# In-projection of a hybrid attention and RG-LRU layer: first block of x in halves, gelu moved into the recurrence, key rotation and diagonals moved between engines

### What is the reference?

```python
def reference(x, p, ...):                     # BATCH 4, SEQ 4096, D_MODEL 1024
    hn = rms_norm(h, mix_norm)
    z = hn @ w_in                             # 1024 -> 1792
    q, k, v, xr, xg = split(z, [512, 640, 768, 1280])
    q = rms_norm(q per head of 64, q_norm);  k = rms_norm(k, k_norm)
    q = axial_rope(q, ...);  k = axial_rope(k, ...)
    y_attn = block_attention(q, k, v)         # 8 query heads, 2 key heads
    xc = depthwise_conv(xr, width 4) + conv_b
    hr = bidirectional_rglru(xc, ...)
    y_lru = hr * gelu(xg)
    h = h + concat(rms_norm(y_attn), rms_norm(y_lru)) @ w_out
    ...                                       # MLP, gated embedding, final norm
```

### What was edited?

Block 0 of x is loaded by two transfers of four row groups each, with a semaphore each; the weight loads from the fourth on wait for the first, and ScalarE squares each half as it arrives. Block 1's squares move from the middle of tiles 2 and 3 on ScalarE to behind their statistics. The four gelu passes leave their place ahead of tile 16 and stand ahead of the recurrence's first gate; block 4's groups are computed one per tile like those of blocks 5 to 7. For tiles 16 to 31 the rotation's sine product and sum are done by VectorE. ScalarE writes the low parts of the diagonals at tiles 24, 26, 28 and 30, VectorE the high parts at tiles 25, 27, 29 and 31.

```diff
--- before.py
+++ after.py
@@ -373,7 +374,7 @@
             for c in range(8):
                 if c == 3:
 
-                    e.wait_ge(d_xT[0], 16)
+                    e.wait_ge(d_x0[0], 16)
                 e.dma_start(out=wsq[c].full(), in_=w_in_v[:, c, 0:768]).then_inc(d_wsq[c], 16)
             tabs(0)
             for c in range(8):
@@ -434,7 +435,9 @@
             def square(out, in_):
                 return e.tensor_tensor(out=out, in0=in_, in1=in_, op=ALU.mult)
 
-            x_load(0)
+            for half in range(2):
+                e.dma_start(out=xT[0].v(2048 * half, [[512, 4], [1, 512]]),
+                            in_=xT_v[:, 4 * half:4 * half + 4, 0:512]).then_inc(d_x0[half], 16)
             q.on(e.memset(identf.full(), 0.0))
             e.memset(ones.full(), 1.0)
             e.memset(onef.full(), 1.0)
@@ -452,7 +455,7 @@
 
             def squares(blk):
 
-                e.wait_ge(d_xT[blk % 3], 16 * (blk // 3 + 1))
+                e.wait_ge(d_xT[blk % 3], 16 * ((blk - 1) // 3 + 1))
                 e.wait_ge(s_ssq, blk)
                 for c in range(4, 8):
                     i_ = square(sqx.c(c * 512, (c + 1) * 512), xT[blk % 3].c(c * 512, (c + 1) * 512))
@@ -489,7 +492,8 @@
                 blk, i = t // 4, t % 4
                 if 4 <= blk < 7 and i == 1:
                     squares(blk + 1)
-                rotate(t)
+                if own(blk):
+                    rotate(t)
                 if t == 1:
                     x_load(2)
                 if t == 3:
@@ -649,8 +653,11 @@
             def qkv(t):
                 blk, i = t // 4, t % 4
                 x_, b0 = xT[blk % 3], (t % 2) * 2
-                if i == 0:
-                    e.wait_ge(d_xT[blk % 3], 16 * (blk // 3 + 1))
+                if t == 0:
+                    e.wait_ge(d_x0[0], 16)
+                    e.wait_ge(d_x0[1], 16)
+                elif i == 0:
+                    e.wait_ge(d_xT[blk % 3], 16 * ((blk - 1) // 3 + 1))
                 if t >= 2:
 
                     e.wait_ge(s_vx, t - 1)
@@ -684,10 +691,6 @@
             for t in range(4, 32):
                 blk, i = t // 4, t % 4
                 n = fm_before(blk)
-                if t == 16:
-
-                    for j in range(4):
-                        fm_group(blk, j, n + j)
                 qkv(t)
                 if i == 0:
                     cols(blk)
@@ -696,8 +699,7 @@
                     qk_transpose(t - 2)
                     fm_group(blk, 2 * i + 1, n + 2 * i + 1)
                 else:
-                    if blk > 4:
-                        fm_group(blk, i, n + i)
+                    fm_group(blk, i, n + i)
                     qk_transpose(t - 2)
                 if blk < 7 and i == 3:
                     ssq(blk + 1)
@@ -830,7 +832,8 @@
             def conv(n):
                 cc, p = n // 4, 3 - n % 4
 
-                e.wait_ge(s_dg, 2 * cc + 2)
+                e.wait_ge(s_dg, cc + 1)
+                e.wait_ge(s_dgl, cc + 1)
                 for half in range(2):
                     for k in range(10):
                         o = p * 1024 + half * 512 + k // 2
@@ -921,10 +924,11 @@
 
 
             def squares(blk, half):
-                if half == 0:
-                    e.wait_ge(d_xT[blk % 3], 16 * (blk // 3 + 1))
-                    if blk:
-                        e.wait_ge(s_ssq, blk)
+                if blk == 0:
+                    e.wait_ge(d_x0[half], 16)
+                elif half == 0:
+                    e.wait_ge(d_xT[blk % 3], 16 * ((blk - 1) // 3 + 1))
+                    e.wait_ge(s_ssq, blk)
                 for c in range(4 * half, 4 * half + 4):
                     i_ = act(sqx.c(c * 512, (c + 1) * 512), xT[blk % 3].c(c * 512, (c + 1) * 512), AF.Square)
                 if half or blk >= 5:
@@ -957,7 +961,7 @@
 
                     e.wait_ge(s_qr, t - 1)
                 act(sqb[k].c(so, 640), PS(b0, 0, [[1, 640 - so]]), AF.Square).then_inc(s_sq, 1)
-                if blk < 4 and i >= 2:
+                if 1 <= blk < 4 and i >= 2:
                     squares(blk + 1, i - 2)
                 elif 4 <= blk < 7 and i == 1:
                     squares(blk + 1, 0)
@@ -982,7 +986,6 @@
                 table("gelu")
                 for cc in range(4):
                     act(GX[cc].full(), GX[cc].full(), AF.Gelu).then_inc(s_gelu, 1)
-                table("ln")
 
             squares(0, 0)
             squares(0, 1)
@@ -991,10 +994,19 @@
                 act(winq.c(c * 768, (c + 1) * 768), wsq[c].full(), AF.Copy, scale=prm.c(P_MIX + c, P_MIX + c + 1)).then_inc(s_winq, 1)
             logs(0)
             columns(0)
+            def diagonals(cc):
+
+                if cc == 0:
+                    e.wait_ge(s_fm, fm_before(6))
+                    e.wait_ge(s_qkv, 24)
+                    e.wait_ge(s_const, 1)
+                    e.wait_ge(s_msc, 1)
+                for k in range(5 * cc, 5 * cc + 5):
+                    i_ = act(dg.c((2 * k + 1) * 128, (2 * k + 2) * 128), identf.full(), AF.Copy, scale=misc.c(M_TLO + k, M_TLO + k + 1))
+                i_.then_inc(s_dgl, 1)
+
             for t in range(32):
                 blk, i = t // 4, t % 4
-                if t == 16:
-                    gelu()
                 if i == 0 and t:
                     columns(blk)
                 part1(t)
@@ -1004,10 +1016,15 @@
                         e.wait_ge(d_wsg[c], 16)
                         act(winf.c(c * 1024 + 512, c * 1024 + 1024), wsg[c].full(), AF.Copy,
                             scale=prm.c(P_MIX + c, P_MIX + c + 1)).then_inc(s_wing, 1)
+                if blk == 0 and i >= 2:
+                    part2(t - 2)
+                    squares(1, i - 2)
                 if blk < 7 and i == 3:
                     logs(blk + 1)
-                if t >= 2:
+                if t >= 4:
                     part2(t - 2)
+                if t >= 24 and t % 2 == 0:
+                    diagonals((t - 24) // 2)
             part2(30)
             part2(31)
 
@@ -1053,6 +1070,8 @@
                     if k + 2 < ROOTS:
                         n.append(square(g + k + 2))
 
+
+            gelu()
 
             e.wait_ge(s_msc, 1)
             for g in range(24):
@@ -1255,8 +1274,22 @@
                 if o:
                     tt(sq_.v(0, [[256, 2], [32, 8], [1, 32]]), qn.v(0, [[256, 2], [32, 8], [1, 32]]),
                        GCq[sl].v(i * 64, [[32, 2], [0, 8], [1, 32]]), ALU.mult)
-                tt(sq_.v(512, [[64, 2], [32, 2], [1, 32]]), qn.v(512, [[64, 2], [32, 2], [1, 32]]),
-                   GCk[sl].v(i * 64, [[32, 2], [0, 2], [1, 32]]), ALU.mult).then_inc(s_cp, 1)
+                i_ = tt(sq_.v(512, [[64, 2], [32, 2], [1, 32]]), qn.v(512, [[64, 2], [32, 2], [1, 32]]),
+                        GCk[sl].v(i * 64, [[32, 2], [0, 2], [1, 32]]), ALU.mult)
+                if o:
+
+                    i_.then_inc(s_cp, 1)
+                    return
+                t2, qr = t2b[k], qrb[t % 3]
+
+                e.wait_ge(s_qr, max(t - 1, 16))
+                n_ = q.on(tt(t2.v(512, [[64, 2], [32, 2], [1, 32]]), qn.v(576, [[-64, 2], [32, 2], [1, 32]]),
+                             GSk[sl].v(i * 64, [[32, 2], [0, 2], [1, 32]]), ALU.mult))
+
+                e.wait_ge(s_qt, t - 2)
+                e.wait_ge(q.sem, n_)
+                tt(qr.v(512, [[32, 2], [64, 2], [1, 32]]), sq_.v(512, [[64, 2], [32, 2], [1, 32]]),
+                   t2.v(512, [[64, 2], [32, 2], [1, 32]]), ALU.add).then_inc(s_qr, 1)
 
             def fm_out(blk, j, n):
                 e.wait_ge(s_fm, n + 1)
@@ -1270,14 +1303,13 @@
                 dst = XR[j].c(2 + blk * 512, 2 + (blk + 1) * 512) if j < 4 else GX[j - 4].c(blk * 512, (blk + 1) * 512)
                 tt(dst, PS(4 + n % 2, 0, [[1, 512]]), sb[blk % 2].full(), ALU.mult).then_inc(s_fme, 1)
 
-            def diagonals(cc, lo):
+            def diagonals(cc):
 
                 e.wait_ge(s_fm, fm_before(6))
                 e.wait_ge(s_qkv, 24)
                 e.wait_ge(s_const, 1)
-                at = M_TLO if lo else M_THI
                 for k in range(5 * cc, 5 * cc + 5):
-                    i_ = ts(dg.c((2 * k + lo) * 128, (2 * k + lo + 1) * 128), identf.full(), misc.c(at + k, at + k + 1), ALU.mult)
+                    i_ = ts(dg.c(2 * k * 128, (2 * k + 1) * 128), identf.full(), misc.c(M_THI + k, M_THI + k + 1), ALU.mult)
                 i_.then_inc(s_dg, 1)
 
             tabs(0)
@@ -1301,21 +1333,18 @@
             for t in range(4, 32):
                 blk, i = t // 4, t % 4
                 n = fm_before(blk)
-                if t == 16:
-                    for j in range(4):
-                        fm_out(blk, j, n + j)
                 part1(t)
                 if own(blk):
                     fm_out(blk, 2 * i, n + 2 * i)
-                elif blk > 4:
+                else:
                     fm_out(blk, i, n + i)
                 part2(t)
                 if own(blk):
```

(7 more changed lines are left out.)

### What did one profiled run look like?

How to read it: one execution, slowest core, us unless ns; L and a number is a source line. 1 busy time by engine, 2 the same in 40 slices (tenths; PEclk the granted TensorE clock), 3 DMA queues, 4 the chain that set the end, 5 groups by cost and what they waited for, 6 DMA issues and landing times.

```text
span 1526.7 us, 20752 instructions; the slowest of 8 cores (1519.4 to 1526.7 us)
## 1 busy us (share of the span) xinstructions
PE 1306.9 (86%) x6208; PEld 528.2 (35%) x6208; DVE 651.5 (43%) x870; ACT 979.6 (64%) x1243; POOL 279.0 (18%) x315
## 2 busy tenths in 40 slices
PE   2799788746267778999999899999889999999995
PEld 1355443212012222333333333333333333344442
DVE  1588474688852223323123532312443322264316
ACT  4445644787899998776657777655778776534204
POOL 1455344111002201100111210001220001130014
PEclk9899899877589999999999999999999999999998
DMA  7624238999910060222321142422204232336441
GB/s 186 122 36 63 43 42 97 111 111 111 114 25 1 1 193 21 93 89 83 110 84 55 56 145 104 145 84 85 78 32 146 83 138 84 111 111 200 152 152 56
DMA packets 45160, 143.07 MB, mean 94 GB/s; under 512 B 13440, under 2 KB 22784, under 8 KB 34176
## 3 DMA queue, kind: packets, MB, share of 16 engines
q1 hardware_dynamic: 32480, 110.29, 21.1%
q0 software_dynamic: 12576, 31.46, 17.3%
HBM read 164.81 MB, written 29.36 MB: 127 GB/s over the span
## 4 chain that ended last, share of the span: by engine, by line
PE 65%; ACT 14%; DVE 8%; issue 8%; DMA 3%; POOL 1%; DVEq 0%; ACTq 0%; SPq 0%; POOLq 0%
PE ps L605 65%; ACT PT L905 8%; DMA xT<-xT 2%; ACT lr L905 1%; ACT L912 1%; DVE HF L1364 1%; DVE H L1195 1%; ACT la L905 1%; ACT li L905 1%; DVE li L1189 1%; POOL wbf L517 1%; DVE li L1195 1%; DMA wsq<-w_in 1%; DVE dg L1192 0%; DVE gz L1189 0%
## 5 line engine op out<-in xcount | busy, mean ns | idle before, releaser
L905 ACT ACTIVATE PT<-ps,misc 128x1024 bf16<-128x1024 f32 x512 | 538.0, 1112 | 116.4 <-PE ps L605 116.0
L605 PE MATMUL ps<-PT,VX 128*128 128x512 bf16 x1024 | 272.4, 389 | 7.1 <-DVE y L1399 7.1
L605 PE MATMUL ps<-QT,KT 64*128 64x512 bf16 x1024 | 173.3, 389 | 73.3 <-ACT PT L905 66.7
L605 PE MATMUL ps<-AT,ring 128*128 128x512 bf16 x1024 | 234.7, 382 | 0.0
L605 PE MATMUL ps<-hb,ring 128*128 128x512 bf16 x960 | 223.2, 379 | 1.0 <-DVE gz L1189 1.0
L1189 DVE TENSOR_TENSOR AT<-rl 128x512 bf16<-128x512 f32 x128 | 88.1, 690 | 229.2 <-ACT rl L905 229.2
L1189 DVE TENSOR_TENSOR gz<-ps,rr 128x512 f32<-128x512 f32 x64 | 44.3, 691 | 286.8 <-PE ps L605 284.7
L435 POOL TENSOR_TENSOR sqh<-H 128x512 bf16<-128x512 f32 x72 | 74.8, 1039 | 405.8 <-DVE H L1189 329.9
L605 PEld LDWEIGHTS ps<-AT,ring 128*128 128x128 bf16 x1024 | 100.9, 99 | 123.0 <-issue 3.9
L905 ACT ACTIVATE rl<-ps 128x512 f32<-128x512 f32 x128 | 76.3, 596 | 103.4 <-PE ps L605 98.8
L605 PEld LDWEIGHTS ps<-PT,VX 128*128 128x128 bf16 x1024 | 80.4, 98 | 164.9 <-issue 106.3
(11 more groups left out here) (124 smaller groups left out, 1373.8 us busy)
## 6 DMA issues: line engine op xcount, KB each, us to landing
ring<-wbf SPq DMA_DIRECT2D x80, 1024.0 KB, 4.8
wbf<-wst POOLq DMA_DIRECT2D x20, 1024.0 KB, 102.6
xT<-xT POOLq DMA_DIRECT2D x8, 1024.0 KB, 11.7
H<-xT SPq DMA_DIRECT2D x4, 2048.0 KB, 12.5
out<-H SPq DMA_DIRECT2D x24, 256.0 KB, 7.8
wsq<-w_in SPq DMA_DIRECT2D x8, 384.0 KB, 8.2
wsf<-w_in SPq DMA_DIRECT2D x8, 256.0 KB, 7.9
wsg<-w_in SPq DMA_DIRECT2D x8, 256.0 KB, 8.7
```

The source lines that it names most:

```text
L605: return e.matmul(out, lhsT=lhsT, rhs=rhs, start=start, stop=stop)
L905: return e.activation(out=out, in_=in_, func=func, **kw)
```

### What were the times without the change?

| quantity | before |
|---|---|
| time, median of 3 | 1529.06 us (1527.83 to 1529.92) |
| profiled execution, its own time | 1528.26 us |
| its span on the slowest core (core 1) | 1526.7 us |
| mean granted TensorE clock, die 0 / die 1 | 0.949 / 0.947 of full speed |
| PE busy (matmul) | 1306.9 us, 86% |
| ACT (ScalarE) busy | 979.6 us, 64% |
| DVE (VectorE) busy | 651.5 us, 43% |
| POOL (GpSimd) busy | 279.0 us, 18% |

### What did the forecast say?

The prediction took the order of waits on ScalarE, VectorE and TensorE to set the pace of the first 250 us, with no engine full. Its terms, -5 -2 -2 -2.5 +2.5 = -9 us, gave 1520 us, between 1512 and 1526.

### Faster or slower?

Change in run time: -1.0%.

The changed kernel took 1513.81 us (median, 1513.03 us the lowest) against 1528.72 us for the kernel before on the same chip: a ratio of 0.9898 with a 95% interval of 0.9882 to 0.9915, or about 15 us less. A second comparison on another chip gave 0.9895 (0.9877 to 0.9913). The prediction had 1520 us, with 1512 to 1526 as its range.

What follows compares the result with a forecast made beforehand.

Steps and rivals of the forecast that it cites:

- 7 from the head: Start of the kernel up to TensorE's unbroken run: 5 us less from the order of squares, 2 us from the halves.
- 4.5 from tiles 16 to 31: Tiles 16 to 31: 2 us less from gelu's move, 2.5 us from the shorter rotation and shared diagonals.
- 2.5 lost in the recurrence: Recurrence: first gate some 10 us after the last KT copy; of 6 us about 3.5 come back, 2.5 us lost.
- block 0 in halves: Head: ScalarE squares and scales earlier, but the transfers still move the same bytes; 2 us less.
- tile 2 no longer waiting for block 1's squares: Head: tile 2 finishes before ScalarE does block 1's squares; 5 us less.
- a slower outcome: Squares hold tile 3, VectorE's products limit sixteen tiles, gelu's delay stays: about 1534 us; chance of slower 0.06.
- 2 us forecast for gelu: Around tile 16: the stretch with gelu took about 20 us, a block without gelu 17.8; 2 us less.
- VectorE's own work hardly changes: Tiles 16 to 31: VectorE's own work per tile stays nearly the same with the rotation moved.
- the forecast's 2.5 us: Tiles 16 to 31: 2.5 us less for the shorter rotation and the shared diagonals in three blocks.

### Why was the prediction right in direction and short in size?

The prediction said 9 us less: 7 from the head, 4.5 from tiles 16 to 31, 2.5 lost in the recurrence. Measured were 15 us less, a ratio of 0.9898 (0.9882 to 0.9915). By means of eight cores the head gave 3.5 us, tiles 16 to 31 gave 16.1 us, 3.1 us were lost from the first convolution to the fifth gate (14.8 and 21.1 us before, 19.2 and 19.8 us after), and the attention, which started 16.5 us earlier, took some 2 us longer to the end. That 1513.8 us lies inside the range is owed in part to luck: the head gave half of its share and the tiles more than three times theirs, and the two errors partly cancel.

**The main cause.** Tiles 16 to 31 lost their waits: from 78.6 us (25.2, 17.3, 16.8 and 19.3 us for blocks 4 to 7) to 62.5 us (17.7, 13.6, 14.9 and 16.3). Three parts of the change act there, and they don't add. The move of gelu alone made the whole kernel 8.7 us faster, the rotation on VectorE alone 11 us. But the changed kernel with gelu put back at tile 16 had a ratio of 0.9880 to before, no worse than the changed kernel's 0.9898; and with the rotation put back on GpSimd it had 0.9902 against 0.9895 on one chip. So either of the two alone carries most of what both give, and with both in place what the second adds, 1 us for the rotation and nothing for gelu, can't be told from zero: the intervals are 3 us wide either way. The new head alone gave 4.9 us (2.9 to 6.9). The diagonals were not run by themselves, and no run left out the head or the diagonals alone from the whole change.

**Head: 7 us forecast, 3.5 us measured.** The forecast had 2 us for block 0 in halves and 5 us for tile 2 no longer waiting for block 1's squares. On the mean of the cores the first products with the weights start 1.9 us earlier (24.5 instead of 26.4 us), so the halves held. The long run of 56 matmuls starts 4.6 us earlier (60.6 instead of 65.2 us), so the new order gave 2.7 us and not 5. On core 5 of the changed kernel ScalarE's squares of block 1 now stand ahead of tile 3's statistics, and tile 3 waits for them:

```profile
53.32 2.18 ACT L908 ACTIVATE sqx<-xT 128x512 bf16<-128x512 bf16 x4
55.40 0.70 ACT L908 ACTIVATE sq<-ps 128x640 f32<-128x640 f32 x1
```

The forecast had named this, that the squares still hold tile 3, only as part of a slower outcome.

The rest of the shortfall is the clock: the long run took 12.6 instead of 11.5 us on the mean. On core 5, where it cost twice the mean, the granted clock averaged 0.66 instead of 0.91 of full speed in 60 to 70 us, and the run ended 2.2 us earlier, not 4.6. That is between the two levels, 1.2 and 2.4 GHz; in stretches of 2 us it fell to 0.50 within a pause of 4.46 us without a matmul, stayed there to 66 us, and was 1.00 from 68 us on. Before, core 5 had paused for 3.57 us at 54.8 us, and its clock was 0.60 and 0.55 from 58 to 62 us; that fell on 16 matmuls ahead of another wait of 2.70 us, and the long run began at 1.00. Over the nine profiled executions and their eight cores each the run took at least 12.0 us on each of the 60 cores that paused for over 4.3 us right ahead of it, and 10.6 us on 9 of the 12 that paused for under 3 us. With the old head the longer pause came on three to six of eight cores, with the new one on 47 of 48, and that is where the earlier start was partly eaten. The Trainium skill, "TensorE: Matmul & The Clock Gate", section "What's actually happening", says that after idleness the gate passes only half of the pulses; this trace agrees with its 0.50 behind the pause.

Nor is the 3.5 us itself exact: three profiles with the old head reach the sum of squares for block 4 at 154.0 to 154.7 us, six with the new one at 150.5 to 152.0.

**Tiles 16 to 23: 2 us forecast for gelu, 5.5 to 10.3 us measured.** The forecast gave block 4 of the kernel before about 20 us and compared it with 17.8 us for block 6, as if that were the price of a block without gelu. This was wrong three times. The 20 us were counted from gelu's table load at 159.56 on; between the same instructions, from one block's sum of squares to the next one's, block 4 took 25.1 us on that core and block 6 16.8, a difference of 8 and not 2. Block 6 itself was held up on VectorE and GpSimd (below), and the damage of the stall did not end with block 4. TensorE had spent block 4's four groups on covering the stall and then had only 1 us of work at full clock for each of tiles 16 to 19; its clock averaged 0.55 in 170 to 180 us and 0.77 in the next 10 us, so block 5's first matmuls ran slow too. With gelu moved and nothing else block 4 took 14.9 us instead of 25.2 and block 5 15.2 instead of 17.3, at a clock of 1.00.

**The rotation: the forecast said that VectorE's own work hardly changes.** It doesn't grow as three products would suggest, since the one product that VectorE had was slow only beside GpSimd's. VectorE's rows for the tile sq on core 5, from 150 to 235 us, before and after (minimum, median and maximum in ns):

```profile
L1189 DVE TENSOR_TENSOR sq<-qn,GCk x18: 537/573/2985, 151.1 to 233.0; 128x128 f32<-128x128 f32 x18
```

```profile
L1208 DVE TENSOR_TENSOR sq<-qn,GCk x17: 291/291/4793, 156.1 to 214.9; 128x128 f32<-128x128 f32 x17
```

Before, the product took 573 ns, while GpSimd's sine product (460 ns) ran at the same time; after, it took 291 ns, and the other two 280 to 290 ns each. VectorE thus paid 0.3 us a tile, and GpSimd's product and sum with their hand-overs left the chain. What the forecast didn't see is the other work of GpSimd, four squares of the next block. In the timeline of block 6 before (core 5) they stand behind the rotation of the block's first tile, 9.7 us into the block:

```profile
206.60 4.02 POOL L435 TENSOR_TENSOR sqx<-xT 128x512 bf16<-128x512 bf16 x4
...
208.10 2.69 DVE L1189 TENSOR_TENSOR sq<-qn,GCk 128x128 f32<-128x128 f32 x1 [0.17 <-DVE qn L1189]
...
213.36 0.22 PE L635 MATMUL ps<-identb,qr 128*128 128x128 bf16 x1 [2.52 <-ACT KT L905]
```

VectorE's product runs for 2.69 us beside them, the tile's statistics come late, and TensorE waits 2.52 us for the copy ahead of its next transpose. After, in block 6 of core 5, GpSimd has no rotation ahead of its squares and starts them 2 us into the block:

```profile
186.02 4.17 POOL L436 TENSOR_TENSOR sqx<-xT 128x512 bf16<-128x512 bf16 x4
...
186.25 0.95 DVE L1208 TENSOR_TENSOR sq<-qn,GCk 128x128 f32<-128x128 f32 x1 [0.24 <-DVE qn L1208]
...
187.12 1.12 DVE L1208 TENSOR_TENSOR t<-qn,GSk 128x128 f32<-128x128 f32 x1
188.35 0.94 DVE L1208 TENSOR_TENSOR qr<-sq,t 128x128 bf16<-128x128 f32 x1
...
195.16 0.22 PE L639 MATMUL ps<-identb,qr 128*128 128x128 bf16 x1 [0.19 <-ACT KT L908]
...
198.52 0.22 PE L639 MATMUL ps<-identb,qr 128*128 128x128 bf16 x1 [0.37 <-ACT KT L908]
```

VectorE still loses about 2 us beside them, but while TensorE has work, and TensorE's waits in the block are 0.19 and 0.37 us. With the rotation alone moved, blocks 5 and 6 fell from 17.3 and 16.8 to 15.0 and 13.9 us. The diagonals seem to give more than their share of the forecast's 2.5 us as well. Their part was not run by itself, but two kernels that differ in them and in the head, both with gelu at tile 16 and the rotation on VectorE, took 19.7 us (diagonals all on VectorE) and 16.5 us (shared) for block 7, and 13.9 and 14.9 us for block 6.

**Why the two parts don't add.** This is read from the traces; no run moved the squares by themselves. First, the maximum of the row above, 4793 ns. It stands at tile 16 on all eight cores (4.77 to 4.79 us). On core 0 of the changed kernel:

```profile
157.72 4.77 DVE L1208 TENSOR_TENSOR sq<-qn,GCk 128x128 f32<-128x128 f32 x1 [0.17 <-DVE qn L1208]
...
158.31 4.03 POOL L436 TENSOR_TENSOR sqx<-xT 128x512 bf16<-128x512 bf16 x4
```

The squares start right behind the last rotation of the own tiles and the issue of a load, and VectorE's product of tile 16 isn't done until all four are through. The Trainium skill, "SBUF — State Buffer", section "SBUF: two separate sides", calls the port pair of the two engines an exclusive lock for the whole instruction, which goes to the one that starts first. The trace agrees that VectorE was shut out, but not with the order: the product is recorded 0.59 us ahead of the first square and takes 0.29 us alone, and VectorE got no turn between the four. Nor is that the rule: beside the same four squares in block 6, above, VectorE's two products and its sum took 0.95, 1.12 and 0.94 us, so that it did get turns. What decides this no run shows. With gelu moved and the rotation still on GpSimd the squares come behind tile 16's rotation, and the product beside them takes 2.77 us (core 0); block 4 takes 14.9 us there and 17.7 us with both. With gelu at tile 16 and the rotation on VectorE, ScalarE's stall keeps VectorE's products away from those squares, and the longest product takes 0.95 us.

Second, the late gelu holds the first gate until 19.2 us behind the convolution's start (the gate wait). With gelu still at tile 16 the rotation's move had cut this wait from 14.8 to 12 us, because GpSimd no longer rotated up to the last tile and its 9.8 us of weight issues no longer stood ahead of the cast. With gelu there, the cast is early for nothing. What is left of the difference, 20.5 and 20.9 us with the rotation on GpSimd against 19.2, goes with the clock: the forty matmuls of the first two convolutions, which the copy ahead of gelu waits for, took 10.2 to 10.5 us on 15 of those sixteen cores and 8.81 us on all eight of the changed kernel, and the sixteenth, with gelu moved alone, had 8.81 and 19.2 us as well.

**Recurrence: 2.5 us lost forecast, 3.1 us measured.** The forecast read the order of the work rightly: the last copy into KT waits for two convolutions, gelu waits for the copy, and the 10 us of ScalarE's idleness ahead of it stay unused (8.81 us after). It put the first gate some 10 us behind the copy, and it came 10.3 us behind it (224.06 and 234.33 us) instead of 4.3. With gelu put one place earlier, ahead of that copy, the gate wait fell from 19.2 to 10.7 us and the ratio to 0.9839 against 0.9895 on one chip. This shows the mechanism, and that the change left some 9 us there.

**What stays open.** Kernels with gelu moved took 1096.7 to 1098.5 us from the start of the attention to the end on the mean of the cores, those without 1094.5 to 1096.2; no run isolated why, and the cores of one kernel differ by more than that. The halves of block 0 and the order of block 1's squares were not measured apart, nor were the diagonals alone.

### What carries over to other kernels?

Before work is moved into an engine's idle time, look at what ends that idle time: work that is put behind the instruction that waits gets none of it, and the same work one place earlier was worth some 9 us here. Gains of parts of a change are not terms of a sum: time each with and without the other, since two of them here won much the same 9 to 11 us. And don't take another stretch of the same kernel as the price of an undisturbed one before asking what holds that one up, and count both between the same instructions.

### What did the runs show of the hardware that was not expected?

VectorE's 128x128 product of float32 operands took 291 ns alone, 573 ns beside one GpSimd product and 4793 ns beside four GpSimd squares in a row (4.03 us): there a run of GpSimd instructions kept VectorE out for its whole length, not for one of them. Elsewhere, beside the same four squares, products took 0.95 and 1.12 us, so how long VectorE is kept out is not a fixed price. The issue of one converting weight load took GpSimd 0.49 us (9.81 us for twenty), long enough to hold up a cast on the chain by 4 us. And on core 5 a run of 56 matmuls that started 4.6 us earlier ended only 2.2 us earlier, at a granted clock of 0.66 instead of 0.91 in the stretch around its start, behind a pause of 4.46 instead of 2.70 us; on the mean of eight cores 1.1 of 4.6 us were eaten.
